# Expert units of a PEER mixer cut by blocks of 32 tokens instead of by pairs of heads

## The edit

Every expert unit is now a block of 32 tokens with all eight heads: units 0 to 3 are the four earlier blocks, oldest first, unit 4 the own block. All blocks are held as quarters, as only the own tokens were. Block 0 goes through outputs, norm, queries and choice first; then come the other four blocks' output projection (one block each) and the other four's norm, and their queries and scores are computed in pieces between the slots of unit 0. The gathers' buffers lie over those of the recurrence, so GpSimd waits for all five blocks' outputs. The norm after the experts, and K and V, are done block by block between the slots of the next unit. VectorE's recurrence takes each head as its forget unit arrives. The value projection, before a three-product split in fp32r, is one fp32 product; two forget units stay split. The weight of a slot is 128x32 in all units.

```diff
-SPLIT = (U_F + 2, U_F + 3, U_I, U_I + 1, U_I + 2, U_I + 3)
+SPLIT = (U_F + 2, U_F + 3)
+BLOCKS = 5
+MINE = 4
-CHOICE = {2: ("keys", 0), 3: ("keys", 1), 5: ("pairs", 0), 6: ("pairs", 1), 8: ("experts", 0), 10: ("experts", 1)}
+CHOICE_0 = {1: ("keys", 0, 1), 2: ("pairs", 0, 1), 3: ("experts", 0, 1), 6: ("keys", 1, 0), 7: ("pairs", 1, 0),
+            8: ("experts", 1, 0), 10: ("keys", 1, 1), 11: ("pairs", 1, 1), 12: ("experts", 1, 1)}
+CHOICE = {2: ("keys", 1, 0), 5: ("keys", 1, 1), 6: ("pairs", 1, 0), 7: ("pairs", 1, 1), 8: ("experts", 1, 0),
+          10: ("experts", 1, 1)}
...
+            pool.wait_ge(o_sum, BLOCKS)
+            pool.wait_ge(state_ready, BLOCKS)
             for layer, (g0, g1) in enumerate(((0, 5 * NG), (5 * NG, 6 * NG))):
...
-                        for i, (w, x) in enumerate(((hi, B.xT_hi), (lo, B.xT_hi), (hi, B.xT_lo))):
-                            for half in range(2):
-                                o = j * D + half * 512
-                                last = pe.matmul(ps[:, 4 + 2 * tb + half, :], x[:, dc, t], w[:, o:o + 512],
+                        for half in range(2):
+                            o = j * D + half * 512
+                            last = pe.matmul(ps[:, 4 + 2 * tb + half, :], B.xT_t[:, dc, tb * P:(tb + 1) * P],
+                                             w[:, o:o + 512], start=(dc == 0), stop=(dc == DC - 1),
...
+            def project(b):
+                bank, at = MIX_PLACE[b]
+                dst = quarters(bank, at, QUART)
+                for k in range(4):
+                    w = unit(U_O0 + k)
+                    for j in range(2):
+                        dc = 2 * k + j
+                        for q in range(PARTS):
+                            last = pe.matmul(dst[q], G.oT[:, dc, b * OWN:(b + 1) * OWN],
+                                             w[:, j * D + q * QUART:j * D + (q + 1) * QUART], start=(dc == 0),
+                                             stop=(dc == DC - 1), skip_group_check=True)
...
+            pe.wait_ge(o_ready, 1)
+            project(0)
+            outputs(3)
+            whole_rows(1, ps[:, 3, QUART:QUART + 2], 1)
+            outputs(4)
+            pe.wait_ge(folds, 1)
+            pe.wait_ge(row_ready, 1)
+            turn_h(0, place(TURN))
+            spread(0, SPREAD[0])
+            pe.wait_ge(hT_ready, 1)
+            queries(0)
+            pe.wait_ge(o_scaled, 2)
+            for b in range(1, BLOCKS):
+                turn_o(b)
+            scores(0)
+            for b in range(1, BLOCKS):
+                pe.wait_ge(o_ready, b + 1)
+                project(b)
+            whole_rows(2, ps[:, 1, 0:8], 4)
+            pe.wait_ge(row_ready, 2)
+            for b in range(1, BLOCKS):
+                turn_h(b, place(MIX_PLACE[b][0], MIX_PLACE[b][1] // QUART))
+            queries(1)
+            scores(1)
...
+            for u in range(5):
+                for i in range(NG):
...
+                    for k in range(GROUP * i, GROUP * (i + 1)):
+                        add_row(u, k)
+                    if u == 0:
+                        n, odd = divmod(i, PIECE_STEP)
+                        if odd == 0:
+                            queries(n + 2)
+                        else:
+                            scores(n + 2)
+                        continue
```

More of the change, by code:

```diff
@@ new lines, in build @@
+        O = overlaid(
+            "outputs",
+            [("sq", [P, BLOCKS, QUART], F32), ("o_row", [P, BLOCKS, QUART], F32)],
+            [("product", [P, 2, D], F32), ("kv_sum", [P, 2 * KV], F32), ("kv_a", [P, 2 * KV], F32)],
+        )
+        G = overlaid(
+            "gates",
+            [("gT", [P, HEADS, WIN], F32), ("oT", [P, HEADS, WIN], F32)],
+            [("kT2", [P, KVH, WIN], F32), ("logit", [P, KVH, WIN], F32), ("prob", [P, KVH, WIN], F32),
+             ("kv_b", [P, 2 * KV], F32)],
+        )
@@ L375, in gather_up @@
                         pool.wait_ge(dots, n - ROWS + 1)
-                    rows(tables_u[layer], B.u_rows, u_in, u, k)
+                    rows(tables_u[layer], V.u_rows, u_in, u, k)
             def gather_down(layer, g):
@@ L488, in _ @@
[L488 to L498 removed]
+            pe.wait_ge(decays, 4)
@@ new lines, in queries @@
+            def queries(n):
+                b, half = divmod(n, 2)
+                if n:
+                    pe.wait_ge(sc_copied, n)
+                dst = quarters(REST, half * QUART, QUART)
+                if n < 10:
+                    w = [unit(U_PQ0 + 4 * half + q).rearrange("p (c k j) -> p k c j", c=2, k=DC)
+                         for q in range(PARTS)]
+                for dc in range(DC):
+                    if n >= 10:
+                        wide = unit(U_PQ1 + dc)
+                    for q in range(PARTS):
+                        if n < 10:
+                            rhs, to = w[q][:, dc], dst[q].rearrange("p (c j) -> p c j", c=2)
+                        else:
+                            rhs, to = wide[:, q * 512 + half * QUART:q * 512 + (half + 1) * QUART], dst[q]
+                        last = pe.matmul(to, hT[:, min(b, MINE), dc, :], rhs, start=(dc == 0), stop=(dc == DC - 1),
+                                         skip_group_check=True)
+                    if n == 11:
+                        last.then_inc(unit_done, 1)
+                if n in (8, 9):
+                    last.then_inc(unit_done, 4)
+                elif n != 11:
+                    last.then_inc(q_done, 1)
@@ new lines, in scores @@
+            def scores(n):
+                b, half = divmod(n, 2)
+                at = half * QUART
+                pe.wait_ge(q_copied, n + 1)
+                for c in range(2):
+                    last = pe.transpose(ps[:, TURN, at + c * P:at + (c + 1) * P], q_rows[:, c * P:(c + 1) * P],
+                                        ident[:])
+                last.then_inc(q_turned, 1)
+                if n in (0, 10):
+                    pe.wait_ge(keys_in, 16 if n == 0 else 32)
+                pe.wait_ge(qT_ready, n + 1)
+                for c in range(2):
+                    for q in range(PARTS):
+                        key = (4 * half + q) * 2 + c if n < 10 else 4 * q + 2 * half + c
+                        last = pe.matmul(ps[q * OWN:(q + 1) * OWN, REST, at + c * P:at + (c + 1) * P],
+                                         q_cols[:, c, q * OWN:(q + 1) * OWN], B.keys_t[:, key, :], start=True,
+                                         stop=True)
+                last.then_inc(sc_ready, 1)
@@ new lines, in _ @@
+            pe.wait_ge(kl_read, 4)
+            gate_unit(0)
+            pe.wait_ge(v_read, 1)
+            state_sum(0, 0)
+            pe.wait_ge(v_read, 2)
+            state_sum(FIRST, 1)
+            gate_unit(1)
+            pe.wait_ge(g_read, 1)
+            outputs(0)
+            state_sum(FIRST + 1, 2)
+            gate_unit(2)
+            state_sum(FIRST + 2, 3)
+            pe.wait_ge(g_read, 2)
+            outputs(1)
+            pe.wait_ge(o_scaled, 1)
+            turn_o(0)
+            gate_unit(3)
@@ new lines, in _, with add_row @@
+            for b in range(1, BLOCKS):
[10 more added lines that the diff above has]
+            scores(1)
+            pe.wait_ge(hT_ready, BLOCKS)
+            def add_row(u, k):
+                n = part(u, k)
+                acc = unit_banks(u)[1]
+                pe.wait_ge(v_in[n % ROWS], 16 * (n // ROWS + 1))
+                pe.wait_ge(weights, n + 1)
+                row = S.v_rows[:, n % ROWS, :]
+                for j in range(PARTS):
+                    last = pe.matmul(ps[j * OWN:(j + 1) * OWN, acc, 0:QUART], weight[:, n % ROWS, :],
+                                     row[:, j * QUART:(j + 1) * QUART], start=(k == 0), stop=(k == SLOTS - 1),
+                                     skip_group_check=True)
+                last.then_inc(v_used, 1)
@@ new lines, in kv_sums @@
+            def kv_sums(b):
+                w = [unit(U_KV + i) for i in range(2)]
+                dst = quarters(REST, 0, 512)
+                for i in range(2):
+                    for q in range(PARTS):
+                        dc = 2 * q + i
+                        last = pe.matmul(dst[q], hT[:, b, dc, :], w[dc // 4][:, dc % 4 * 2 * KV:(dc % 4 + 1) * 2 * KV],
+                                         start=(i == 0), stop=(i == 1), skip_group_check=True)
+                if b == MINE:
+                    last.then_inc(unit_done, 2)
+                else:
+                    last.then_inc(kv_summed, 1)
@@ L576, in quarter_unit @@
+            pe.wait_ge(roped, 1)
+            for b in range(KVH):
+                last = pe.transpose(ps[0:HD, 5, b * P:(b + 1) * P], O.kv_a[:, b * HD:(b + 1) * HD], ident[:])
+            last.then_inc(a_turned, 1)
             def quarter_unit(u, k, bank, act):
                 w = unit(u)
+                dst = quarters(bank, 0, QUART)
                 for j in range(2):
@@ new lines, in _, with root, rms_root @@
+            act.wait_ge(unit_done, U_I + 4)
```

(97 more changed lines are left out.)

1189 lines of the change are left out of this document (480 added, 709 removed).

## The computation

```python
def _hgrn2(h, w_in, lb, norm_w, w_o):
    proj = h @ w_in
    q, f, i, g = jnp.split(proj, [H * DK, 2 * H * DK, 2 * H * DK + H * DV], axis=-1)
    q = jax.nn.silu(q.astype(F32))
    fg = lbf + (1.0 - lbf) * jax.nn.sigmoid(f.astype(F32))
    ...
    def step(state, xs):
        qd_n, kl_n, v_n, dec_n = xs
        o = jnp.einsum('bhid,bhde->bhie', qd_n, state)
        state = state * dec_n[..., None] + jnp.einsum('bhid,bhie->bhde', kl_n, v_n)
        return state, o
    ...
    o = o.reshape(B, S, H * DV) * norm_w.astype(F32) * jax.nn.silu(g.astype(F32))
    return o.astype(h.dtype) @ w_o

def _peer(h, w_pq, sub_keys, u_tab, v_tab):
    q = (xf @ w_pq).astype(F32).reshape(T, PEER_HEADS, 2, PEER_HALF)
    s = jnp.einsum('thcd,hckd->thck', q, sub_keys.astype(F32))
    s1, i1 = lax.top_k(s[:, :, 0], K)
    s2, i2 = lax.top_k(s[:, :, 1], K)
    cand = (s1[..., :, None] + s2[..., None, :]).reshape(T, PEER_HEADS, K * K)
    cidx = (i1[..., :, None] * NK + i2[..., None, :]).reshape(T, PEER_HEADS, K * K)
    top_s, j = lax.top_k(cand, K)
    idx = jnp.take_along_axis(cidx, j, axis=-1)
    gate = jax.nn.softmax(top_s, axis=-1)
    ...
        a = jnp.einsum('td,thkd->thk', xb.astype(F32), u_tab[ib].astype(F32))
        w = gb * jax.nn.gelu(a, approximate=False)
        return jnp.einsum('thk,thkd->td', w, v_tab[ib].astype(F32))
```

## The kernel as it stood

| | |
|---|---|
| time, median of 3 runs | 920.49 us (911.67 to 938.86) |
| time of the profiled execution | 912.85 us |
| its span, slowest core (5) | 910.9 us |
| spans of the 8 cores | 871.5 to 910.9 us |
| PE / DVE / ACT / POOL busy | 66% / 56% / 11% / 45% |
| DMA moved | 256.28 MB, mean 281 GB/s |
| of it the gathers (q0) | 201.11 MB |
| chain that ended last | DMA 43%, PE 25%, DVE 15%, issue 10% |

### One profiled run, no edit

The page is one execution under the profiler, slowest core; times in us unless marked ns, Lnnn a source line. Parts: engine busy times, 40 slices in busy tenths (PEclk is TensorE's granted clock), DMA queues, the critical chain, the costliest instruction groups (busy, mean ns, idle before and its releaser), DMA issues.

```text
span 910.9 us, 8245 instructions; the slowest of 8 cores (871.5 to 910.9 us)
## 1 busy us (share of the span) xinstructions
PE 597.3 (66%) x2640; PEld 323.4 (36%) x2640; DVE 507.9 (56%) x1309; ACT 99.1 (11%) x214; POOL 409.6 (45%) x419
## 2 busy tenths in 40 slices
PE   5997799897997766777667767665226457313233
PEld 3996695794463222223222222221002123100000
DVE  1599552666457467645765577644644431564345
ACT  2341020120020001000010001000100021100000
POOL 3061000074356555565746566566554300176551
PEclk8999799879899788787989888998557566755555
DMA  8985006799697999999999999999998998199994
GB/s 240 344 279 194 1 2 209 264 292 323 244 334 237 331 318 329 300 316 320 321 320 319 336 318 346 320 330 330 315 329 309 321 348 304 43 315 316 318 349 169
DMA packets 64618, 256.28 MB, mean 281 GB/s; under 512 B 7536, under 2 KB 7680, under 8 KB 58560
## 3 DMA queue, kind: packets, MB, share of 16 engines
q0 software_dynamic: 55648, 201.11, 67.2%
q1 hardware_dynamic: 8928, 54.66, 17.6%
HBM read 256.52 MB, written 0.13 MB: 282 GB/s over the span
## 4 chain that ended last, share of the span: by engine, by line
DMA 43%; PE 25%; DVE 15%; issue 10%; POOL 4%; ACT 2%; SPq 0%; POOLq 0%; DVEq 0%
DMA u_rows<-u_dram,expert 30%; DMA v_rows<-v_dram,expert 11%; PE ps L686 8%; PE ps L406 4%; POOL v_rows L360 2%; POOL u_rows L360 2%; DVE tmp L1070 2%; PE ps L419 2%; DMA raw<-stream_dram 1%; PE ps L459 1%; DVE decT L1069 1%; PE ps L514 1%; PE ps L583 1%; DVE product L1283 1%; PE ps L792 1%
## 5 line engine op out<-in xcount | busy, mean ns | idle before, releaser
L1283 DVE SCALAR_TENSOR_TENSOR product<-u_rows,ps 128x1024 f32<-128x1024 f32 x192 | 232.7, 1220 | 233.9 <-DMA u_rows<-u_dram,expert 228.5
L686 PE MATMUL ps<-v_rows,weight 128*128 128x512 f32 x512 | 283.7, 706 | 114.9 <-DVE weight L1296 61.8
L360 POOL DMA_INDIRECT u_rows<-u_dram,expert x192 | 190.9, 994 | 261.3 <-DVE expert L1257 189.4
L360 POOL DMA_INDIRECT v_rows<-v_dram,expert x192 | 190.7, 993 | 179.5 <-PE ps L686 98.6
L686 PEld LDWEIGHTS ps<-v_rows,weight 128*128 128x128 f32 x512 | 109.0, 224 | 286.4 <-DMA v_rows<-v_dram,expert 157.9
L690 PE MATMUL ps<-v_rows,weight 128*32 128x256 f32 x512 | 63.1, 598 | 144.5 <-DVE weight L1296 83.4
L690 PEld LDWEIGHTS ps<-v_rows,weight 128*32 128x32 f32 x512 | 13.5, 136 | 193.8 <-DMA v_rows<-v_dram,expert 183.8
L906 ACT ACTIVATE gelu<-dot 128x2 f32<-128x2 f32 x96 | 19.0, 203 | 489.6 <-DVE product L1283 489.6
L1296 DVE TENSOR_SCALAR weight<-ident,gelu,gate 128x128 f32<-128x128 f32 x128 | 39.6, 360 | 26.2 <-ACT gelu L906 26.2
L406 PE MATMUL ps<-xT_t,raw 128*128 128x160 f32 (+1 forms) x288 | 42.7, 309 | 0.0
L406 PEld LDWEIGHTS ps<-xT_t,raw 128*128 128x128 f32 x288 | 41.0, 190 | 1.2 <-issue 0.2
(11 more groups left out here) (287 smaller groups left out, 612.0 us busy)
## 6 DMA issues: line engine op xcount, KB each, us to landing
raw<-stream_dram SPq DMA_DIRECT2D x45, 1024.0 KB, 12.4
u_rows<-u_dram,expert POOLq DMA_INDIRECT x192, 15.7
v_rows<-v_dram,expert POOLq DMA_INDIRECT x192, 15.5
ln_par<-ln_dram SPq DMA_DIRECT2D x4, 512.0 KB, 9.3
keys_t<-keys_dram SPq DMA_DIRECT2D x2, 1024.0 KB, 13.9
xT_t<-xT_dram SPq DMA_DIRECT2D x4, 256.0 KB, 7.5
raw<-stream_dram SPq DMA_DIRECT2D x2, 512.0 KB, 9.9
ln_par_b<-ln_b_dram SPq DMA_DIRECT2D x4, 256.0 KB, 9.9
```

What stands on the lines that cost most here:

```text
L360: pool.indirect_dma_start(to[:, n % ROWS, :], None, table, bass.IndirectOffsetOnAxis(ap=B.expert[:, u, k:k + 1], axis=0), bounds_check=NKE ...
L686: last = pe.matmul(acc[:, f], B.weight[:, n % ROWS, :], row[:, f], start=first, stop=end, skip_group_check=True)
L1283: dve.scalar_tensor_tensor(B.product[:, n % 2, :], r, 1.0, h, ALU.mult, ALU.mult, accum_out=B.dot[:, u, k:k + 1]).then_inc(dots, 1)
```

## On the chip

The edit saved 3.4% of the run time.

The kernel takes 884.4 us after the change (median) against 920.49 us before. The ratio is 0.9655, 95% interval 0.9579 to 0.9732: faster by 3.5%. In some executions one die runs longer at a lower granted clock; ratios and the table of the five kernels leave these out, except on the chip of the first look, where every execution of the kernel before was of that kind. The profiled execution took 882.71 us, its span on the slowest core (6) is 881.0 us, against 910.9 us on core 5 before.

The account below looks back on a forecast made before the run. The prediction took the DMA to bound the gather slots once queries were done. Savings of 17 us before the first gather, 5 in the gathers and 3 in layer 1, together 25 to 28 us, gave 894 us, range 873 to 920.

Parts of the forecast that it names:

- What bounds the gather stretch: Layer 0 gathers: once queries are out of the way, slots follow the DMA, 3.2 us each; TensorE does not bound later rows.
- The first gather, 17 us earlier: Start of layer 0: smaller projection, fewer passes and earlier recurrence bring the first gather from 182.5 to near 165 us.
- no loss: Value projection ahead of the gathers: plain products take 28 us on TensorE against 30 us for the split.
- the outputs of all five blocks: Ahead of layer 0's first gather: the gathers wait for these outputs, adding about 5 us.
- the recurrence, expected to end near 70 us: VectorE before the first gather: starting with the first forget unit, it ends near 70 instead of 96.6 us, hidden behind queries and values.
- The gather stretch, 5 us shorter: Layer 0 gathers: only the first 100 us can gain, some 5 us, as smaller weighted sums relieve TensorE.
- Layer 1, 3 us: Layer 1's choice starts from half the queries, saving 3 us.
- The sum: Whole kernel: earlier first gather, gather stretch and layer 1 together save 25 to 28 us.
- The other side: First gather units: interruptions by four other blocks keep 4.2 us a slot, costing 40 us, about 940 us; slower by over 2%: 0.12.

Follow-up runs that it names:

- the five kernels: On one chip: before 927.9 us, changed 895.5; changed with gathers held 906.7, with all projections first 910.7, with zero-weight products doubling the sums 892.7.
- the first look: One chip, kernel before 940.77 us: that with plain fp32 values 933.75; changed kernel with gathers held 914.59, sums doubled 910.77, all projections first 916.28.
- the first comparison: The whole change against the kernel before, untouched: 884.4 us against 920.49 us, ratio 0.9655.

## Looking back

### Why the prediction was right in its total, and where its terms missed

The gain has two causes, and both are DMA time that no longer stands idle; the DMA sets the pace of layer 0's expert rows.

The first lies in the first unit of gathers, and on the two chips where it can be told apart from the start it gives most of the gain. In the kernel before, GpSimd waited there for TensorE to give back the buffers of value rows, and the DMA stood partly idle meanwhile. Two kernels with almost the same first gather (168 to 178 us on cores 4 to 7), run on one chip, show it: in the kernel before with plain fp32 values the DMA share between 200 and 320 us was 0.71 to 0.86, in the changed kernel with its gathers held back 0.93 to 0.95, 20 us less idle time on average, and the times were 933.75 and 914.59 us. On a second chip the changed kernel with its gathers held back took 906.7 us against 927.9 us before the change, 21 us less with hardly an earlier start (170.6 to 179.7 us on cores 4 to 7, against 176.4 to 182.5 us before the change on the first chip). Which part of the change closed the gaps, the narrower sums or the smaller pieces of queries between the slots, is not separated; narrow sums done twice did not bring them back.

The second is the start. The first gather goes out 31.7 us earlier (150.8 us instead of 182.5 us), but part of that is given back, because the second half of the query weights, 4.2 MB, now loads among the gathers and no longer ahead of them. With the gathers held back by 28 us the changed kernel took 906.7 us against 895.5 us on the same chip: 28 us of delay cost 11.2 us, near the 12 to 15 us of idle DMA time that the delay added. In the traces of the first comparison the two causes are of nearly equal size: the DMA's idle time ahead of the first gather fell by 13 us (42% of 150.8 us instead of 42% of 182.5 us), and in the gather stretch by 11 us.

- **What bounds the gather stretch.** The prediction said that the slots follow the DMA once the queries are out of the way, and that TensorE does not bound them. Right: with every weighted sum followed by a second set of products with zeros, TensorE was 67 us busier in 460 us and the kernel took 892.7 us instead of 895.5 us. In either, 140 value rows were asked for in those 460 us.
- **The first gather, 17 us earlier.** The direction and the mechanism were right, the size was half of the real 31.7 us. Two parts were missed. First, the prediction compared the value projection by TensorE's time only (28 for 30 us) and called it "no loss". It is a gain: the split had GpSimd subtract 1 MB of weights at a time in 4.8 us, and VectorE's recurrence was held up beside it, one scan taking 4.91 us instead of 0.69 us. In the kernel before with the value projection alone in plain fp32, the output projection started 7.0 us earlier on core 5 (on average 6.4 us on cores 4 to 7) and the kernel took 7.0 us less (933.75 for 940.77 us; 3.5 us between the fastest executions). Second, the outputs of all five blocks were charged with 5 us ahead of the gathers. The added wait was never the last one: VectorE's choice released the first gather. One block's outputs take 1.4 us; those of two more blocks stand ahead of block 0's projection, 2.8 us, and those of the last two run while VectorE norms block 0. A third part was right: the recurrence, expected to end near 70 us, ended near 63 us, and TensorE no longer waited for it. The rest of the 31.7 us is in the start of the projection, 13 us earlier beyond the 7 us of the plain values, and in the way from there to the first gather, 29.9 us instead of 41.6 us, of which the projection itself is 10.5 us. How the 13 us divide between the early recurrence and the smaller attention, state and gate pieces was not tried.
- **The block's lead.** That one block goes first matters by itself: with the projections of all blocks ahead of block 0's queries, the kernel took 910.7 us instead of 895.5 us.
- **The gather stretch, 5 us shorter.** This step failed: it is 6.0 us longer. The prediction looked at the share of the first 100 us (0.85) and expected a third of the idle part back. It came back whole, the share there is 1.00, and over the stretch the idle DMA time fell from 22 to 11 us; on the chip with 0.71 to 0.86 it was worth 20 us. So the effect that the prediction priced at 5 us was worth two to four times that. But the stretch carries 176.0 MB where it carried 171.4 MB, and 4.6 MB at 322 GB/s are 14 us. The query weights used to load ahead of the first gather, under the projection and the choice: between 145 and 182.5 us the DMA of the kernel before moved 286 GB/s, and it had nothing else to do. In the changed kernel 4.2 MB of weights land among the gathers of 140 to 190 us.
- **Layer 1, 3 us.** Measured 4.2 us in the whole rest behind layer 0's last row; what gave them was not tried by itself.
- **The sum.** The terms 17, 5 and 3 gave 25 to 28 us; the stretches show 31.7 less, 6.0 more and 4.2 less, 29.9 us. The two large misses, 14.7 us and 11.0 us, have opposite signs and most of them cancelled. That the forecast of 894 us came near the measured 884.4 us is thus partly luck. But the misses also belong together: who lets the gathers start earlier, lets them start before the weights are in.
- **The other side.** The first unit was feared to go at 4.2 us a slot because everything interrupts it. In the first 100 us from 160 us on, 29 value rows went out, 3.4 us each, with the weights in the same stretch; the DMA was never short of requests.

### What to carry to other kernels

Where a DMA-bound stretch follows a compute-bound start, reckon in idle DMA time and bytes: a gather that starts 30 us earlier is worth only the part of the 30 us in which the DMA would otherwise have stood still. Ask what else used to run in that gap; weights that hid there now stand in the gathers' way. Look for gaps inside the stretch as well: a share of 0.85 in its first 100 us was the sign of a large gain here. And before an operation is moved or changed for the sake of one engine, look at what the helpers did beside it: here the splitting on GpSimd cost VectorE 15 us and the projection behind it 7 us, and the split product was no faster on TensorE (30 us for 28 us).

### What the runs showed of the hardware

- A VectorE operation with two SBUF inputs next to a GpSimd subtraction of 128x2048 takes that subtraction's time: 4.65, 4.91 and 4.74 us for operations that take 0.42, 0.69 and 0.43 us, in the kernel before between 49 and 72 us. The reciprocals, with one input, kept their 1.75 us.
- TensorE's granted clock fell where it had less to do: 0.82 on average in the gather stretch before, 0.61 after, between the levels of 1.2 and 2.4 GHz. With doubled sums the mean between 240 and 700 us was 0.77 instead of 0.60, and 67% more instructions (2695 for 1610) cost 34% more busy time (265 for 198 us).
- A core's gather rate differs between chips: the changed kernel moved 322 to 327 GB/s from the first to the last gather of layer 0 on cores 4 to 7 of one chip, and 316 and 317 GB/s on cores 4 and 5 of another. The ratio of the same two kernels was 0.9655, 0.969 and 0.965 on three chips.
